# Last stage of a two-layer trunk: a tile's reciprocal, scaling and store moved behind the next tile's first piece

**Trace summary.** The page is one execution under the profiler, slowest core; times in us unless marked ns, Lnnn a source line. Parts: engine busy times, 40 slices in busy tenths (PEclk is TensorE's granted clock), DMA queues, the critical chain, the costliest instruction groups (busy, mean ns, idle before and its releaser), DMA issues.

```text
span 451.4 us, 7826 instructions; the slowest of 8 cores (448.9 to 451.4 us)
## 1 busy us (share of the span) xinstructions
PE 426.8 (95%) x2375; PEld 196.4 (44%) x2375; DVE 298.6 (66%) x643; ACT 176.7 (39%) x298; POOL 155.0 (34%) x248
## 2 busy tenths in 40 slices
PE   2888989999999999999999999999999999999991
PEld 1333435444444444444444444444444444444441
DVE  2767546676984677867487666677656654877644
ACT  3434134374123824249133751137312651433244
POOL 8364001710035453651047282171004310470043
PEclk9999999999999999999999999999999999999997
DMA  7999999991609814640538004010040004320013
GB/s 194 174 172 165 204 258 201 175 165 26 96 10 169 146 32 114 203 127 1 71 115 273 11 7 93 1 31 3 1 94 1 1 1 80 119 106 5 1 55 133
DMA packets 35833, 43.28 MB, mean 96 GB/s; under 512 B 27256, under 2 KB 27888, under 8 KB 34224
## 3 DMA queue, kind: packets, MB, share of 16 engines
q0 software_dynamic: 4288, 20.45, 24.4%
q1 hardware_dynamic: 5296, 14.88, 10.8%
q10 hardware_dynamic: 26208, 7.45, 8.9%
HBM read 42.19 MB, written 10.09 MB: 116 GB/s over the span
## 4 chain that ended last, share of the span: by engine, by line
PE 84%; DMA 6%; POOL 3%; ACT 2%; issue 2%; DVE 2%; another core or an unknown queue 0%; ACTq 0%; DVEq 0%; POOLq 0%
PE pF L546 56%; PE pF L1094 22%; DMA win<-win_h 6%; PE pF L1061 2%; PE pF L1023 1%; ACT vscr L836 1%; PE pT L576 1%; DVE xg L1103 1%; POOL win L323 1%; PE pF L576 1%; PE pF L1052 1%; ACT hT L884 0%; POOL smp L723 0%; POOL vnf L723 0%; PE pT L513 0%
## 5 line engine op out<-in xcount | busy, mean ns | idle before, releaser
L546 PE MATMUL pF<-hT,win 128*128 128x512 bf16 x1024 | 231.5, 379 | 3.2 <-DMA win<-win_h 2.4
L546 PEld LDWEIGHTS pF<-hT,win 128*128 128x128 bf16 x1024 | 98.5, 98 | 119.4 <-issue 6.3
L1094 PE MATMUL pF<-wout,mix 128*128 128x512 bf16 (+1 forms) x520 | 113.5, 376 | 1.8 <-DMA wout<-wout_h 1.7
L1094 PEld LDWEIGHTS pF<-wout,mix 128*128 128x128 bf16 x520 | 50.0, 98 | 60.6 <-issue 3.8
L1103 DVE TENSOR_TENSOR xg<-pF,xg 128x512 f32<-128x512 f32 (+1 forms) x65 | 43.1, 678 | 29.9 <-PE pF L1094 29.5
L546 PE MATMUL pF<-win,hT 128*128 128x512 bf16 x256 | 57.0, 379 | 0.1
L454 POOL TENSOR_SCALAR ssx<-ssx 128x1 f32<-128x1 f32 (+3 forms) x24 | 9.7, 404 | 137.1 <-ACT vscr L491 129.1
L491 ACT ACTIVATE vscr<-xg 128x1024 bf16<-128x1024 f32 x40 | 42.2, 1056 | 36.5 <-DVE xg L1103 24.0
L503 ACT ACTIVATE hb<-xg,ssx 128x1024 bf16<-128x1024 f32 x28 | 30.7, 1141 | 59.4 <-PE pF L1094 55.6
L632 ACT ACTIVATE vscr<-pF 128x512 f32<-128x512 f32 x32 | 19.1, 597 | 69.8 <-PE pF L546 52.8
L454 POOL TENSOR_SCALAR ss<-ss 128x4 f32<-128x4 f32 (+1 forms) x34 | 10.4, 307 | 95.9 <-DVE ss L635 95.3
(11 more groups left out here) (115 smaller groups left out, 344.8 us busy)
## 6 DMA issues: line engine op xcount, KB each, us to landing
win<-win_h POOLq DMA_DIRECT2D x8, 1024.0 KB, 48.5
y<-xg SPq DMA_DIRECT2D x12, 512.0 KB, 3.1
xg<-x SPq DMA_DIRECT2D x9, 512.0 KB, 4.9
wout<-wout_h POOLq DMA_DIRECT2D x4, 1024.0 KB, 33.8
xg<-x POOLq DMA_DIRECT2D x7, 512.0 KB, 49.3
win<-win_h POOLq DMA_DIRECT2D x4, 256.0 KB, 13.2
win<-win_h POOLq DMA_DIRECT2D x2, 512.0 KB, 20.0
y<-hT SPq DMA_DIRECT2D x4, 256.0 KB, 2.1
```

What stands on the lines that cost most here:

```text
L546: r = h.matmul(out=out_ap, lhsT=lhsT(k), rhs=rhs(k), start=(k == 0), stop=(k == 7))
L1094: r = h.matmul(out=pf[:, 0:w], lhsT=mix[:, k, i * 128:(i + 1) * 128], rhs=wout[l][:, hf, k, c0:c0 + w], start=(k == 0), stop=(k == 7))
```

**Timings so far.**

| | us |
|---|---|
| median of 3 runs | 452.1 (451.95 to 452.25) |
| the profiled execution's own time | 452.96 |
| its span, slowest core | 451.4 (the 8 cores: 448.9 to 451.4) |
| TensorE busy | 426.8 (95%) |
| VectorE busy | 298.6 (66%) |
| ScalarE busy | 176.7 (39%) |
| GpSimd busy | 155.0 (34%) |

**Computes.**

```python
def rmsnorm(x, g):
    xf = x.astype(jnp.float32)
    y = xf * lax.rsqrt(jnp.mean(xf * xf, axis=-1, keepdims=True) + EPS)
    return (y * g.astype(jnp.float32)).astype(x.dtype)

def layer(x, ...):
    ...
    y = x + jnp.einsum('bte,ed->btd', jnp.concatenate([a_out, b_out], axis=-1), w_out)
...
y_prompt = rmsnorm(yp, final_norm_g)
```

**Change tried.** A tile's reciprocal, its two scalings and its stores are no longer emitted at the end of the tile but after the next tile's first piece (its addition, square and product with the weight); for the last tile they stay at its end. The mean of a tile's first piece (`mean_part`, first form) is computed on GpSimd instead of VectorE, and stands ahead of that piece's product with the weight. The products with the weight go to GpSimd for tiles 0 to 2 and to VectorE for all three pieces of the last tile; before, the last tile's 512-wide one was on GpSimd.

```diff
-                S.emit(DVE, lambda h: h.tensor_scalar(out=rsx[:, a:a + 1], in0=ssx[:, a:a + 1], scalar1=EPS,
-                                                      scalar2=None, op0=ALU.add),
+                S.emit(POOL, lambda h: h.tensor_scalar(out=rsx[:, a:a + 1], in0=ssx[:, a:a + 1], scalar1=EPS,
+                                                       scalar2=None, op0=ALU.add),
                        reads=[buf(f"ssx_{a}")], writes=[buf(f"rsx_{a}")])
 
-            def rstd_parts(self, i, last):
+            def root(self, i, last):
                 c, c1 = self.cols(i)[last], self.cols(i)[last - 1]
-                self.cr = c
+                self.cr[i] = c
                 S.emit(ACT, lambda h: h.activation(out=rsx[:, c:c + 1], in_=ssx[:, c:c + 1], func=AF.Sqrt,
                                                    bias=rsx[:, c1:c1 + 1]),
                        reads=[buf(f"ssx_{c}"), buf(f"rsx_{c1}")], writes=[buf(f"rsx_{c}")])
+
+            def recip(self, i):
+                c = self.cr[i]
                 S.emit(DVE, lambda h: h.reciprocal(out=rsx[:, c:c + 1], in_=rsx[:, c:c + 1]),
                        reads=[buf(f"rsx_{c}")], writes=[buf(f"rsx_{c}")])
 
             def times_g(self, i, c):
                 xa = xap(self.G, i)[:, c]
-                S.emit(POOL if c.stop - c.start == 512 else DVE, lambda h: h.tensor_tensor(out=yt[:, i % 2, c], in0=xa, in1=g_bc[:, c], op=ALU.mult),
+                S.emit(POOL if i < TPG - 1 else DVE, lambda h: h.tensor_tensor(out=yt[:, i % 2, c], in0=xa, in1=g_bc[:, c], op=ALU.mult),
...
                     for p, c in enumerate(pieces):
                         out_cols(i, c)
                         fin.square_part(i, p, c)
-                        fin.times_g(i, c)
                         if p + 2 == len(pieces):
                             fin.mean_part(i, p)
-                    fin.rstd_parts(i, len(pieces) - 1)
-                    fin.store_parts(i, pieces)
+                        fin.times_g(i, c)
+                        if p == 0 and i:
+                            fin.recip(i - 1)
+                            fin.store_parts(i - 1)
+                    fin.root(i, len(pieces) - 1)
+                    if i == TPG - 1:
+                        fin.recip(i)
+                        fin.store_parts(i)
                     continue
```

More of the change, by code:

```diff
@@ L815, in __init__ @@
                 self.c2 = self.c1 + TPG
+                self.cr = {}
                 ctr["c"] += TPG + 1
@@ L871, in quarters, with store_parts @@
                 return range(c.start // 256, c.stop // 256)
-            def store_parts(self, i, pieces):
-                c = self.cr
+            def store_parts(self, i):
+                c = self.cr[i]
                 t = self.G * TPG + i
```

**Estimate beforehand.** The prediction took the VectorE and ScalarE chain, about 3.2 us behind TensorE, to set the end. Most comes back in the last tile; its last addition at about 444.9 instead of 445.94 us gains 1.0: 451.1 us, range 450.0 to 452.4.

**After the run.** Change in run time: -0.24%.

| | before | after |
|---|---|---|
| median of the runs timed together, us | 452.18 | 451.0 |
| ratio | | 0.9976 (95%: 0.9965 to 0.9987) |
| spans of the 8 cores in the profiled execution, us | 448.9 to 451.4 | 446.5 to 449.5 |
| tail, median of the 8 cores (lowest to highest), us | 23.8 (23.7 to 23.9) | 22.6 (22.5 to 22.9) |
| busy TensorE, VectorE, ScalarE, GpSimd, us | 426.8, 298.6, 176.7, 155.0 | 427.7, 297.9, 176.6, 155.0 |

The change made the kernel 1.1 us faster (0.24% of 452.18); the few much longer runs, in a slower state of the chip, are in the medians, which differ by 1.2, and not in the ratio. The tail is the time from a core's first output product of the last stage to the end of its span; in the trace after, 449.5 − 426.92 = 22.6 us on the slowest core.

What follows compares the result with a forecast made beforehand.

Steps and rivals of the forecast that it cites:

- The chain lags TensorE by about 3.2 us, and the change takes the lag from the first pieces: Last stage: VectorE and ScalarE steps run about 3.2 us behind TensorE over three tiles; changed, first pieces' additions follow TensorE's pace.
- GpSimd, with a mean per tile ahead of its two products, keeps up: Last stage: a 0.40 us mean, two 1.27 us products and the square's wait fit about a tile's 3.5 us on GpSimd.
- the other side of the forecast: GpSimd's mean takes twice its row and falls behind; last reciprocal a tile's microsecond later, 452.8 us; chance of slower 0.10.
- The last tile's first product, on VectorE, starts only when GpSimd and tile 1's store are done: Last tile: VectorE's first product waits for GpSimd's tile 2 product, ending near 441.5 us, and tile 1's store (2.1 us).
- the sum: Last tile: from 441.6 us, about 0.75 for product and 0.9 for reciprocal and scaling; second addition near 443.2, not 443.9.
- the 2.1 us of the prediction: Last tile: time put for tile 1's store, which the buffer of the first product must wait for.
- 0.75 us for the product and 0.9 for tile 2's reciprocal and scaling: Last tile, before its second addition: about 0.75 us for VectorE's first product, 0.9 for reciprocal and scaling with their hand-overs.
- From the second addition to the last, 1.7 us: Last tile: second addition near 443.2 us, last at about 444.9 instead of 445.94; second product 0.9 us less without GpSimd.
- It priced VectorE's product beside GpSimd: VectorE products are held up while GpSimd multiplies: one of half the width took 1.30 us beside it, 0.43 alone.

**Why the prediction was right.**

The cause, outright: in the last stage VectorE's additions ran behind TensorE because each tile's reciprocal and scaling stood in VectorE's list ahead of the next tile's first addition. Much of what that cost was a wait. The reciprocal needs ScalarE's square root, and for it VectorE stood idle 1.36 us in each of the tiles 0 to 2, with the addition behind it; this is tile 1 in the kernel before:

```profile
438.22 0.16 DVE L862 RECIPROCAL ssx<-ssx 128x1 f32<-128x1 f32 x1 [1.36 <-ACT ssx L859]
```

A tile took 4.5 us so, while TensorE needs 3.45. With the reciprocal moved behind the next addition that wait is gone (the same step after has no idle time of this kind ahead of it), and the additions follow TensorE: the first addition of the last tile, tile 3, starts 3.1 us earlier, and 1.2 us of that reach the end of the span. With the order alone changed the kernel took 451.22 us beside 452.51 for the one before (ratio 0.9975, the changed kernel's own being 0.9976); with the order alone put back it took 454.78, slower than before.

The tail below is the time from the last stage's first output product on TensorE to the end of the span: 23.8 us before, 22.6 after.

The forecast was 451.1 us, a gain of 1.0; measured were 451.0 and a gain of 1.1.

- *The chain lags TensorE by about 3.2 us, and the change takes the lag from the first pieces.* Right: 3.1 us, with the addition released by TensorE in the trace after. The prediction named the reciprocal and the scaling as what stood in the way; the wait for ScalarE's root ahead of them, the larger part, it did not name there.
- *GpSimd, with a mean per tile ahead of its two products, keeps up.* Right, with the new order: the last tile's first addition waits for TensorE alone, though VectorE's scaling waits 0.4 us for GpSimd's products in tiles 0 and 1. The mean took 0.21 to 0.23 us where 0.40 was put. Without the new order the same mean closed a ring of waits (GpSimd for ScalarE's square, VectorE's scaling for GpSimd, the next addition for the scaling, the next square for the addition) of 5.0 us a tile, and the kernel was 0.6% slower; the other side of the forecast named such a lag, and it was there in that combination alone.
- *The last tile's first product, on VectorE, starts only when GpSimd and tile 1's store are done.* Right in time: it started about 0.1 us before the point where the sum had it, 1.20 us behind the addition's start. Which of the two binds was left open: it is the store, and of its two halves the one that ScalarE issues, 2.29 us from issue to landing (the 2.1 us of the prediction are the other half's). With memory of its own for the last tile the product started 0.4 us earlier, beside GpSimd, and took 0.75 us instead of 0.69; the tail fell by 0.3 us and the kernel took 450.68 us.
- *0.75 us for the product and 0.9 for tile 2's reciprocal and scaling.* Too much: 0.69 and about 0.6 (product start to second addition, 1.27 us in all). With tile 2's reciprocal and scalings left out this step shrank by 0.66 us and the tail by 0.45.
- *From the second addition to the last, 1.7 us.* Too little: 1.95. The second product no longer meets GpSimd (0.43 us instead of 1.30), but it stands behind the mean, which waits 1.02 us for ScalarE's square, so what was freed there was given back: it was 1.95 us before as well. The last two errors, 0.4 us too much and 0.25 too little, largely cancel, and by luck the gain came out closer than its terms.

So of the 3.1 us about 1.9 are given back in the last tile, all between its first and second additions: the wait for a store, a product that GpSimd did before, and tile 2's reciprocal and scaling, which used to come ahead. The move of that product to VectorE costs more than it gives where nothing collides: with it put back on GpSimd, half of the cores had a tail of 21.9 to 22.0 us instead of 22.6. On the other half VectorE's scaling collided with that product, and they had 22.4 to 22.6, no more than with the change. So changed, the kernel took 450.5 us, ratio 0.9959 (0.9941 to 0.9978); the changed one's ratio, 0.9976 (0.9965 to 0.9987), was measured apart, and the intervals overlap, so the times alone do not settle it.

What the prediction did not have at all is that collision. It priced VectorE's product beside GpSimd, but not VectorE's scaling, which took 1.6 us instead of 0.49 when a GpSimd product began 0.05 us behind it. With the order alone changed, and so the mean on VectorE, the collision hit tile 1's scaling on the four cores with the longest tails (22.9 to 23.0 us, against 21.9 to 22.6 on those without it). With the mean on GpSimd it hit that scaling on no core: the scaling starts 0.8 us earlier there, and the products start behind the mean, after the scaling's end. That this is the use of the mean on GpSimd is read from these starts; no run took it by itself. The Trainium skill, "SBUF — State Buffer", section "Who interferes with whom", says that `tensor_scalar` may run in a mode that takes the port pair which VectorE shares with GpSimd, and that then the later one waits in full. The trace agrees in that one of the two runs its usual length, and the other ends only behind it: the scaling of 1.59 us ended 0.28 us after a product that took its usual 1.27. Which of the two is the later one does not show in the starts that the profile records: within 0.05 us of each other, the one recorded later went first.

**What to carry to other kernels.**

When an engine works through a list in order, what a finished tile still needs, above all a step that waits for another engine, belongs behind the next tile's first step. But count what this puts into the last tile: of 3.1 us won on the way, 1.9 came back there. Where VectorE and GpSimd work on SBUF at a time, look which of their starts lie close together. Here two of them were set apart by a DMA's landing alone, and cores fell on both sides of a collision of 1.1 us; where a small step, the mean, stood ahead of GpSimd's products, no core did.

**What the runs showed of the hardware.**

A collision of a VectorE scaling (128x512, f32, in place) with a GpSimd product of the same size is decided by hundredths of a microsecond. In the kernel with the order alone changed and in the one with the last tile's first product put back on GpSimd, there are sixteen such pairs in which the product's recorded start lies 0.00 to 0.45 us behind the scaling's. In the eight with 0.00 to 0.05 us the scaling took 1.56 to 1.60 us and the product its usual 1.27. In the eight with 0.06 us or more the scaling took its usual 0.49, and the product took longer the sooner it came: 1.53 us at 0.08, 1.27 again at 0.45. So the one whose start is recorded first is not always the one that goes first, and cores of one execution fell on both sides. Whichever went first kept its usual time.
